# A decoder trunk's unit ends by token tile: norm, queries, scores and routing of one tile beside the other's

**Trace summary.** The page is one execution under the profiler, slowest core; times in us unless marked ns, Lnnn a source line. Parts: engine busy times, 40 slices in busy tenths (PEclk is TensorE's granted clock), DMA queues, the critical chain, the costliest instruction groups (busy, mean ns, idle before and its releaser), DMA issues. The chain is left out here.

```text
span 2845.3 us, 26333 instructions
## 1 busy us (share of the span) xinstructions
PE 2335.9 (82%) x10436; PEld 1886.0 (66%) x10436; DVE 1683.5 (59%) x2458; ACT 526.9 (19%) x927; POOL 751.6 (26%) x554
## 2 busy tenths in 40 slices
PE   7999999999788879799966667699887959067778
PEld 7888888788667768587855556588776847023233
DVE  1233331255888766857468876555787776855552
ACT  0422220113322220111023210110344001000101
POOL 1000000001323213412336532002454334154441
PEclk9999999899998889799988878699998969589998
DMA  4422215346877669866999989348999987299995
GB/s 184 148 89 72 77 52 192 111 153 240 349 290 262 260 250 391 342 246 265 385 395 360 384 347 393 125 174 343 396 350 373 364 356 304 112 406 422 378 422 234
DMA packets 92585, 782.36 MB, mean 275 GB/s; under 512 B 10224, under 2 KB 10288, under 8 KB 10416
## 3 DMA queue, kind: packets, MB, share of 16 engines
q0 software_dynamic: 73728, 536.90, 47.5%
q1 hardware_dynamic: 18736, 243.78, 21.8%
HBM read 772.25 MB, written 8.39 MB: 274 GB/s over the span
## 5 line engine op out<-in xcount | busy, mean ns | idle before, releaser
L1760 DVE CUSTOM_DVE_ANT_0 UR<-UR,X 128x2048 f32<-128x2048 f32 x256 | 587.1, 2296 | 252.2 <-DMA UR<-in_peer_u,idx 245.8
L653 PE MATMUL banks<-XT,W 128*128 128x256 f32 x3072 | 676.2, 383 | 6.4 <-ACT XT L1107 6.4
L653 PEld LDWEIGHTS banks<-XT,W 128*128 128x128 f32 x3072 | 589.5, 192 | 92.9 <-issue 11.8
L607 POOL DMA_INDIRECT UR<-in_peer_u,idx x256 | 374.1, 1461 | 1043.2 <-DVE gate L1750 752.4
L607 POOL DMA_INDIRECT VR<-in_peer_v,idx x256 | 366.2, 1431 | 979.8 <-DVE VR L1784 762.4
L1784 DVE SCALAR_TENSOR_TENSOR VR<-VR,coef 128x2048 f32<-128x2048 f32 x186 | 437.0, 2350 | 151.7 <-DMA VR<-in_peer_v,idx 137.9
L1036 PE MATMUL acc<-VR,diag 128*128 128x512 f32 x512 | 241.1, 619 | 154.4 <-DMA VR<-in_peer_v,idx 146.0
L661 PE MATMUL banks<-W,MIX 128*128 128x256 f32 x1536 | 341.0, 385 | 17.0 <-DVE MIX L1567 9.5
L661 PEld LDWEIGHTS banks<-W,MIX 128*128 128x128 f32 x1536 | 295.5, 193 | 62.9 <-issue 21.9
L1036 PEld LDWEIGHTS acc<-VR,diag 128*128 128x128 f32 x512 | 96.5, 196 | 294.6 <-issue 246.1
L720 PE MATMUL acc<-XT,W 128*128 128x256 f32 x1024 | 266.3, 407 | 0.0
(11 more groups left out here) (223 smaller groups left out, 2292.5 us busy)
## 6 DMA issues: line engine op xcount, KB each, us to landing
W<-in_gdn_chunks SPq DMA_DIRECT2D x28, 2048.0 KB, 7.8
W<-in_sb_chunks SPq DMA_DIRECT2D x28, 2048.0 KB, 10.8
W<-in_out_chunks SPq DMA_DIRECT2D x32, 1536.0 KB, 8.2
W<-in_query_chunks SPq DMA_DIRECT2D x16, 2048.0 KB, 11.2
W<-in_kv_chunks SPq DMA_DIRECT2D x8, 2048.0 KB, 7.9
X<-in_x SPq DMA_DIRECT2D x3, 2048.0 KB, 9.6
UR<-in_peer_u,idx POOLq DMA_INDIRECT x256, 10.5
VR<-in_peer_v,idx POOLq DMA_INDIRECT x256, 9.4
```

Source lines behind the costliest of these rows:

```text
L607: pool.indirect_dma_start(ring[:, n % RING, :], None, rows, bass.IndirectOffsetOnAxis(idx[:, u % 2, t, s:s + 1], 0)).then_inc(landed[n % R ...
L653: last = pe.matmul(sub(ps, 2)[:, b, :], w[:, k, b * P:b * P + P], src[:, k, :], start=(k == 0), stop=(k == kt - 1))
L1760: dve.tensor_tensor_reduce(a, a, X[:, TU * UNITS[u][1] + k // SLOTS, :], 1.0, 0.0, ALU.mult, ALU.add, hdot[:, gi, k % GROUP:k % GROUP + 1] ...
```

**Starting point.**

| what | before |
|---|---|
| time, median of 3 runs | 2845.44 us (2844.02 to 2849.13) |
| the profiled execution: own time, span | 2847.36 us, 2845.3 us |
| granted TensorE clock, mean | 0.902 of full speed |
| PE busy (matmuls) | 2335.9 us, 82% |
| DVE (VectorE) busy | 1683.5 us, 59% |
| ACT (ScalarE) busy | 526.9 us, 19% |
| bytes moved, mean rate | 782.36 MB, 275 GB/s |

**Reference program.**

```python
# S = 512 tokens, D = 2048, two layers: i = 0 gated delta rule, i = 1 stick-breaking attention
for i in range(2):
    p = x @ w_in[i]                                    # the mixer's inputs
    mix = mixer_i(p); mem_o = memory_attention(p, mem, mem_w_kv[i])
    y = concat([mix, mem_o]) @ w_out[i]                # 1536 -> 2048
    x = layer_norm(DN_ALPHA * x + y, ln_mix_g[i], ln_mix_b[i])
    f = peer(x, peer_w_q[i], peer_keys[i], peer_u[i], peer_v[i])
    x = layer_norm(DN_ALPHA * x + f, ln_ffn_g[i], ln_ffn_b[i])

def layer_norm(x, g, b):
    return (x - mean(x)) * rsqrt(var(x) + LN_EPS) * g + b

def peer(x, w_q, keys, u_tab, v_tab):
    s = (x @ w_q) x keys                               # 4 heads, 2 halves, 128 keys each
    # top 16 of each half, top 8 of the 256 sums: 32 experts a token, softmax gates
    h = sum(x * u_tab[expert]); act = gelu(h) * gate
    return sum(act * v_tab[expert])                    # rows of 2048 floats, gathered
```

**Patch.**

- The last two column chunks of the output projection are done per tile: tile 0's two, then tile 1's two. After a tile's last chunk VectorE takes its mean and spread and writes (x - mean) * rstd in place, in two halves (`hat`), without gain and shift.
- TensorE turns this (`turn_tile`), and ScalarE applies gain and shift as it evicts the turned copy: there they are one number for each partition, `turned_norms`, so it evicts block by block, 128x128 for kind 0 and 128x256 for kind 1 (`tile_turned`, `next_turned`). `X` gets gain and shift later, beside queries (kind 0) or beside the next unit's projection (kind 1), in `final_chunk`.
- Queries are made for one tile, 128 columns for each matmul: tile 0 with the weight chunks in the order 0, 1, 2, 3, then the scores of tile 0, then tile 1 with 2, 3, 0, 1. Chunks 0 and 1 are loaded again, so a unit loads six query chunks instead of four. The turning of tile 1 stands after the second query chunk of tile 0.
- The norm of kind 1 stands beside the queries for unit 2 alone, and beside the next layer's memory projection for unit 1.
- `STEPS_AT` is laid out anew: a number of slots for each stage (`SLOTS_IN`), spread in it by `WEIGHTS`; in units 1 and 3 the last 12 and 14 steps are held back (`HELD`) until both tiles are routed.

The diff, cut to its core (`plan`, the costs at its calls, and loads follow these orders):

```diff
+    RESIDUAL_WITH_MEMORY, RESIDUAL_BESIDE_QUERIES = 1, 2
+    QUERY_ORDER = ((0, 1, 2, 3), (2, 3, 0, 1))
+    LATE = (NOUT - 2, NOUT - 1)
+    PLAN, LOADS, USER, FIRST, LAST = {}, {}, {}, [], []
...
+    SLOTS_IN = ({}, {"proj": 10, "mix": 30, "memory": 4, "out": 13, "back": 4},
+                {"proj": 16, "mix": 27, "memory": 4, "out": 13, "back": 4},
+                {"proj": 14, "mix": 26, "memory": 4, "out": 12, "back": 4})
+    HELD = (0, 12, 0, 14)
+    WEIGHTS = {
+        "ktok": 0.7, "vtok": 0.7, "bcb": 0.9, "bcg": 0.9, "seg": 0.9, "kq": 0.6, "kk": 0.9, "T0": 0.7, "w": 0.7, "u": 0.7,
+        "P": 1.8, "TPU": 1.8, "ws": 0.6, "o": 0.6, "ds": 0.6, "oss": 1.4, "z": 1.0, "later": 2.0, "sbo": 2.0, "score": 0.0,
+        "xT": 0.0, "norm_g": 0.0, "norm_b": 0.0, "ba": 0.0, "gcum": 0.0, "l2": 0.0, "rows": 0.0,
     }
...
+                plan("out", u, w, cost=2.0)
+        for t in range(TU):
+            for w in LATE:
+                plan("out", u, w, t)
+        stage("back")
+        for i, w in enumerate(QUERY_ORDER[0] + QUERY_ORDER[1][2:]):
...
+        per_slot = (STEPS - HELD[u]) / sum(SLOTS_IN[u].values())
+        weights = {a: sum(WEIGHT[n] for n in range(FIRST[u], LAST[u]) if STAGE_OF[n] == a) for a in SLOTS_IN[u]}
         for n in range(FIRST[u], LAST[u]):
-            STEPS_AT[n] = (u - 1, int(STEPS * max(0.0, so_far / whole)))
-            so_far += COSTS[n]
-        STEPS_AT[LAST[u]] = (u - 1, STEPS)
+            STEPS_AT[n] = (u - 1, int(so_far * per_slot))
+            a = STAGE_OF[n]
+            so_far += SLOTS_IN[u][a] * WEIGHT[n] / weights[a]
+        STEPS_AT[LAST[u]] = (u - 1, STEPS - HELD[u])
+    STEPS_AT[PLAN["kv", 1, 2]] = (RESIDUAL_WITH_MEMORY - 1, STEPS)
 
...
+            def turn_tile(u, t):
+
+                hats = hats_before(0, u, t)
+                for j in range(4):
+                    ps = sub(group("xT", u, 1, t, j))
+                    pe.wait_ge(hat_made, hats + j // 2 + 1)
+                    for i in range(SUB):
+                        k = SUB * j + i
+                        last = pe.transpose(ps[:, i, :], X[:, TU * UNITS[u][1] + t, k * P:k * P + P], ident[:, :])
+                    done(last)
+
...
+            def query(u, t, i):
+
+                w = QUERY_ORDER[t][i]
+                ps = sub(group("qry", u, t, w)[:, 0:2 * P], 2)
+                a = weights("qry", u, w, 4 + i - 2 if t and i >= 2 else w)
+                for b in range(2):
+                    for k in range(KT):
+                        if i == 0 and b == 0 and k % SUB == 0:
+                            was_read(pe, "xT", u, 1, t, k // SUB)
+                        last = pe.matmul(ps[:, b, :], a[:, k, b * P:b * P + P], xT[:, k, t * P:t * P + P],
+                                         start=(k == 0), stop=(k == KT - 1))
+                done(last)
...
             def queries(u):
-                for w in range(NQRY):
-                    by_feature(group("qry", u, w), weights("qry", u, w), xT, KT)
-                    if NORM_BESIDE_QUERIES[u]:
-                        for c in CHUNKS_AFTER_QUERY[w]:
-                            norm_vectors(1, u - 1, c)
...
+                turn_tile(u, 0)
+                for i in range(NQRY):
+                    query(u, 0, i)
+                    if i == 1:
+                        turn_tile(u, 1)
+                    if i >= 2:
+                        norm_vectors(0, u, 2 * i - 4)
+                        norm_vectors(0, u, 2 * i - 3)
+                scores(u, 0)
+                for i in range(NQRY):
+                    query(u, 1, i)
+                scores(u, 1)
...
+            def tile_turned(u, t):
+                for j in range(4):
+                    experts_full(act, "xT", u, 1, t, j)
+                    ps = sub(bank("xT", u, 1, t, j))
+                    for i in range(SUB):
+                        k = SUB * j + i
+                        ins = act.activation(xT[:, k, t * P:t * P + P], ps[:, i, :], ACT.Identity,
+                                             scale=gain(0, u, k), bias=shift(0, u, k))
+                    read(ins, "xT", u, 1, t, j)
...
+                experts.before("out", u, LATE[1], 0)
+                norm(0, u, 0)
+                experts.before("out", u, LATE[1], 1)
+                tile_turned(u, 0)
+                norm(0, u, 1)
+                query(u, 0, 0)
+                query(u, 0, 1)
+                tile_turned(u, 1)
+                query(u, 0, 2)
+                query(u, 0, 3)
+                scores(u, 0)
+                if u == RESIDUAL_BESIDE_QUERIES:
+                    norm(1, u - 1)
+                query(u, 1, 0)
+                query(u, 1, 1)
+                routing_exp(u, 0)
+                query(u, 1, 2)
+                query(u, 1, 3)
+                scores(u, 1)
...
-                link(ins)
+                        dve.bn_stats(stats[0][:, t, w, :], X[:, t0 + t, WCOLS * w:WCOLS * (w + 1)])
+                for t in range(TU):
+                    for w in LATE:
+                        experts_full(dve, "out", u, w, t)
+                        a = X[:, t0 + t, WCOLS * w:WCOLS * (w + 1)]
+                        read(dve.scalar_tensor_tensor(out=a, in0=a, scalar=ALPHA, in1=bank("out", u, w, t)[:, 0:WCOLS],
+                                                      op0=ALU.mult, op1=ALU.add), "out", u, w, t)
+                        ins = dve.bn_stats(stats[0][:, t, w, :], a)
+                    link(ins)
+                    norm_start(0, u, t)
+                    hat(0, u, t)
+
+            def hat(kind, u, *tile):
+
+                t0 = TU * UNITS[u][1]
+                for i in range(2):
+                    for t in tile or range(TU):
+                        a = X[:, t0 + t, D // 2 * i:D // 2 * (i + 1)]
+                        dve.tensor_scalar(a, a, mv[:, t, 0:1], rstd[:, t, 1:2], ALU.subtract, ALU.mult).then_inc(hat_made, 1)
+
+            def final_chunk(kind, u, c):
+
+                t0 = TU * UNITS[u][1]
+                if c == 0:
+                    for j in range(4 if kind == 0 else 8):
+                        experts_full(dve, "xT", *((u, 1, 1, j) if kind == 0 else (u + HALVES, 0, j)))
+                for name, op in (("norm_g", ALU.mult), ("norm_b", ALU.add)):
+                    experts_full(dve, name, kind, u, c)
+                    a = X[:, t0:t0 + TU, 512 * c:512 * c + 512]
+                    b = bank(name, kind, u, c)[:, None, :].to_broadcast([P, TU, 512])
+                    read(dve.tensor_tensor(a, a, b, op), name, kind, u, c)
...
                 out_projection(u)
-                norm(0, u)
-                if NORM_BESIDE_QUERIES[u]:
-                    experts.before("qry", u, 0)
-                    norm(1, u - 1)
+                for c in range(4):
+                    final_chunk(0, u, c)
+                experts.before("score", u, 0, 0)
+                if u == RESIDUAL_BESIDE_QUERIES:
+                    norm_start(1, u - 1)
+                    hat(1, u - 1)
                 queries(u)
-                if NORM_AFTER_ROUTING[u]:
-                    norm(1, u - 1)
+                if u == RESIDUAL_WITH_MEMORY:
+                    experts.rest(u - 1)
+                    norm_start(1, u - 1)
+                    hat(1, u - 1)
             last_unit = len(UNITS) - 1
+            experts.rest(last_unit - 1)
```

More of the change, by code:

```diff
@@ L73, in plan, with load @@
-        COSTS.append(cost * (STICK_SHARE[UNITS[name[1]][1]] if stick else SHARE.get(name[0], 1.0)))
-    def load(*name):
+        STAGE_OF.append(STAGE[0])
+        WEIGHT.append(WEIGHTS.get(name[0], 1.0) if cost is None else cost)
+    def load(*name, user=None):
         LOADS[name] = len(LOADS)
[L77 to L87, removed]
+        USER[LOADS[name]] = user or name
@@ L89, in heads_ahead, with plan_vectors @@
+    def plan_vectors(kind, u, chunks, *tile):
+        for c in chunks:
+            plan("norm_g", kind, u, c, *tile)
+            plan("norm_b", kind, u, c, *tile)
     def heads_ahead(u):
@@ L117, in plan_memory @@
             load("kv", l, w)
[L118 removed]
+            plan("kv", l, w, cost=0.0)
     def plan_scan(u, j, i):
@@ L156, in build @@
             load("proj", u, w)
-            plan("proj", u, w, cost=14.0)
+            plan("proj", u, w, cost=0.0 if w < 2 and u != 2 else 1.0)
+            if l % 2 and 1 <= w < 5:
+                plan_vectors(1, u - HALVES, (w - 1,))
             if l % 2 == 0:
@@ L475, in norm_index, with hats_before, gain, shift @@
             return norms.index(name)
+        def hats_before(*name):
+            return sum(2 if kind == 0 else 2 * TU for kind, *_ in norms[:norm_index(*name)])
+        def gain(kind, u, k):
+            return turned_norms[:, 2 * kind, UNITS[u][0], k:k + 1]
+        def shift(kind, u, k):
+            return turned_norms[:, 2 * kind + 1, UNITS[u][0], k:k + 1]
         def bank(*name):
@@ L655, in by_feature, with by_token @@
                 done(last)
-            def by_token(ps, w, src, kt):
```

(76 more changed lines are left out.)

165 lines of the change are left out of this document (83 added, 82 removed).

**Outcome.** The edit cost 1.6% of the run time.

| what | before | after |
|---|---|---|
| time, median of 4 runs | 2844.99 us | 2892.28 us (2889.37 to 2894.82) |
| ratio, 95% interval | | 1.0163 (1.0145 to 1.0181): slower |
| profiled execution: own time, span | 2847.36, 2845.3 us | 2894.67, 2892.2 us |
| granted TensorE clock, mean | 0.902 | 0.904 |
| PE, DVE, ACT busy | 2335.9, 1683.5, 526.9 us | 2341.7, 1692.9, 576.9 us |

A forecast was written before the change was run, and what follows sets the result against it. TensorE was taken to bound the kernel up to about 2.42 ms, then the last unit's gathers. Terms: -60 + 30 - 32 = -62 us, about -70 with the clock; likeliest 2776 us, range 2715 to 2832.

The forecast's parts named there:

- Removed: some 60 of 88 us of waits for the norm: At the four unit ends, TensorE's waits before the queries for both tiles' norm and turning: some 60 of 88 us go.
- Matmuls of 128 columns are not dearer: In the queries: 0.119 us for 128 columns against 0.228 us for 256; twice as many cost 5% more, 3 us a unit.
- Added: 40 us at most, 30 likely: Over four units: reloaded query weights, 4 to 6 us of wait a unit, and small evictions, 3 us; 40 us at most.
- Last unit: 32 us: After the last scores: 20 us from routing tile 0 beside tile 1's queries, some 12 us from starting routing sooner.
- With less idling the matmuls gain a little: In slices where TensorE idles, granted clock is 6 to 8 tenths; less idling moves the sum from -62 to about -70 us.
- The way to the other side: In the mixer, repaced expert steps block small operations: wait of 90.1 us doubled, +90 us, 2865 us; slower given 0.09.

The follow-up runs named there:

- the runs with 203 us: The changed kernel with the old shares of expert steps, 2875.65 us, and the same with the last steps spread to the last query, 2847.28 us.

**Why the prediction was wrong.**

**Main cause.** The time is lost in the mixing stages, +91.0 us in three units, because the new table puts 10 more expert steps of VectorE (dots and value sums on gathered rows) into each of them. The same shares in the old order of work lengthened the mixing by 92 us and took the kernel to 2919.3 us; with the 10 steps put into the projection the changed kernel takes 2837.7 us, 55 us less than as given and 0.4% less than before. This cause is shown from both sides.

**"Removed: some 60 of 88 us of waits for the norm."** In size this held: the waits at the norm vectors and the turning fell from 87.7 to 28.4 us (15 us came back as small waits at `hat` and `final_chunk`), and the three unit ends are 73 us shorter, 16 of which only moved to the projections. But these were not waits for the norm alone. Half of them (40.9 us) were waits for a bank of PSUM that VectorE empties, and of a 13.3 us wait before the turning VectorE spent 9.3 us on two dots and two value sums; all of the 28.4 us left are waits for a bank, too, of 8 us at most. The removal failed as a gain of the kernel. While PE waited there, VectorE was not idle: in the end of unit 3 it did 12 dots and 18 value sums in 116 us, after the change 4 and 7 in 88 us. These steps have to be done somewhere, and the prediction had no term for them. That is the step that failed. With the old shares kept in the new order, the mixing fell by 99 us, but the ends grew by 72 and a projection by 10, and the time went only from 2892 to 2876 us.

**What a step costs.** A slot (one dot, one value sum, two gathers of 1 MB) costs about 7.9 us in unit 3's mixing, by the slope over the runs. VectorE's arithmetic is 2.3 + 2.35 us of it. With that arithmetic cut to a quarter in both orders, seven more value sums still cost 42 us of mixing (226 us against 184), 6 us each with their dots, VectorE waiting 93 us for rows instead of 46 while the DMA engines were 0.97 busy at 394 GB/s: the gathers have a price of their own. Where PE waits for it, it pays again in clock: granted 0.82 instead of 0.90 in that mixing, 7.4 us more for the same 721 instructions. The Trainium skill, "DMA: Bandwidth & Descriptors", section "Where 436 GB/s comes from", names 435 GB/s as the ceiling of the ports; 394 and 403 GB/s in two stretches of about 200 us are 91 and 93% of it. For transfers between HBM (the memory that weights and expert rows come from) and SBUF, the same section of the Trainium skill says that a limit of about 358 GB/s binds; the measured rates lie above that, and the measurement decides.

**"Matmuls of 128 columns are not dearer."** Right in a steady row: 128 of them take 14.46 us, 0.113 us each, half of the 0.228 us of 256 columns. With the rows behind a wait (one of 128 took 16.07 us) the queries of unit 3 took 61.5 us against 58.3, so the 3 us a unit that the prediction named came about even so.

**"Added: 40 us at most, 30 likely."** The parts were 4 to 6 us of wait, 3 us of eviction and 3 us of matmuls in each of four units: 28 to 36 us without the matmuls and 40 to 48 with them, not 30. Measured was about as much, but in another place, and that it fits is luck. The reloaded query chunks cost 7.7 us of wait in the whole kernel (they land in 8.8 us). The output projections cost 24.6 us: the last chunk is now wanted after half a chunk's work, and PE waits 5.4 to 5.9 us for it in each of units 1 to 3. The projections are 19.6 us longer, 16 of them by the norm vectors that left the ends.

**"Last unit: 32 us."** From the last scores to the end it was 12.5 us, beside the 28 us that the unit's end itself is shorter. Nor can the 12.5 us be put down to the routing alone: in the old order of work, the new shares alone shortened this stretch from 430.7 to 412.6 us. The routing of the first tile does run beside the second's queries, but the steps held back behind both routings keep the last value gathers of the unit before from being issued, and GpSimd issues in order. GpSimd after the change:

```profile
2497.78 2.93 POOL L641 DMA_INDIRECT VR<-in_peer_v,idx  x1 [61.04 <-DVE VR L1893]
...
2509.12 3.03 POOL L641 DMA_INDIRECT UR<-in_peer_u,idx  x1 [0.30 <-issue]
```

It stood 61 us, and the last unit's first gather left 35 us after the last scores (2474.0 us), against 39 us before (2453.3 after 2414.6).

**"With less idling the matmuls gain a little", 8 us.** It did not come: the mean granted clock was 0.904 against 0.902, and the matmuls took 5.8 us more.

**The way to the other side** was named in kind, expert steps that block the mixer, but given too little: +90 us for one wait doubled, and 9% of chance. That wait grew by 30 us (90.1 to 119.8); the mixing grew by 91 us through it, its neighbours and the clock.

**The order of instructions on VectorE** carries all of this. After the change both tiles were routed 13 us into unit 3's projection instead of 36 us (1921.9 - 1909.1 against 1931.3 - 1895.4), but the first dot stood 22 us behind that, at a wait for TensorE, with rows already on their way; the projection held 13 dots and 3 sums before and after. The Trainium skill, "TensorE: Matmul & The Clock Gate", section "Architectural detail: the array is 16× 32×32, not 1× 128×128", calls the queues of ScalarE and VectorE strict FIFO; the 19.07 us of idle time in front of a ready dot agree.

**What stays open.** The 55 us that came back with the steps in the projection are split by one kernel: letting the steps start in the first two projection chunks gave 13 us, the rest came with the smaller number in the mixing, and the two were not tried the other way round. Why unit 3's mixing stayed at 230 us there, when the table has the same 48 steps there as in the runs with 203 us, is a backlog by the counts: 41 steps were due before it, 21 dots and 12 sums, and 17 and 7 were done in the projection. That the gathers set this limit is argued and not shown. The held steps were not taken out alone in the changed kernel.

**What to carry to other kernels.**

An engine's wait is a gain only if the work that another engine does in it has a place elsewhere: count, stage by stage, the items of background work that are done in the wait (here 12 dots and 18 sums in one unit's end) and give each its price where it will land. Background work that is dealt out by a table has to be dealt out anew with each change of the order, and best into stages where the foreground engine needs nothing of the engine that does it; here the projection, not the mixing. A new wait early in such a stage (the norm vectors in front of the first dot) takes that room away again.

**What the runs showed of the hardware.**

- A float32 matmul instruction of 128 columns in a steady row took 0.113 us and one of 256 columns 0.228 us, with a new weight load in front of each, profiled at 192 ns: the loads stayed hidden at 128 columns.
- With VectorE's expert operations at a quarter of their width, gathers of 1 MB and weight loads of 2 MB together moved 394 and 403 GB/s over some 200 us, at 0.97 and 0.99 of the DMA engines' time. With the last unit's gathers alone a slot of two took 5.0 us, about 420 GB/s (2.1 MB / 5.0 us).
- The granted clock followed PE's waits within a stage: 0.90 in a mixing with 40 us of waits for VectorE at its two main lines, 0.82 with 85 us, for the same instructions.
